# Replacing two-microsecond fences by waits at the first work on a buffer, in an eight-core hybrid attention kernel

## The diff under test

- `enter` and the epochs are gone. `place` now looks, for every buffer, at the buffers that had the same bytes before, and notes (`claims`) at the first operation of each engine on the new buffer the planned time by which those are done. Only at these operations does the engine wait (`claim`), for TensorE, ScalarE and VectorE up to that time, and for GpSimd only where the old buffer is one of `ku`, `kw`, `cs` (their lifetimes are stretched by 20 us in the plan).
- Two lifetimes that share bytes have to lie 1.5 us apart in the plan, in place of a whole epoch between them. Of the placements that fit, all 400 trials are looked at and the one with the fewest tight successions is taken.
- The swaps `kw` and `ky` are planned 6 us longer, so that what waits for them is placed later in the lists. TensorE's first work, and that of ScalarE and VectorE, is planned from 12, 19, 24 or 26 us on by role, not from 9 us. The look-ahead and the choice of the copying engine have new constants.
- Before phase 3 the planner no longer finishes all pending work (`self.due(True)`); the closing sums of the last query blocks are placed among the output matmuls. Each output tile still waits for the blocks that it needs.

```diff
-BEGIN, LATE, MB_US = 9.0, .2, 2.95
-TUNE = ((6, 6, 1.2, 3, 8, 4), (6, 0, 1.2, 3, 8, 6), (6, 0, 2.6, 4, 5, 6), (6, 2, 2.6, 4, 6, 6))
+POOLS = ("ku", "kw", "cs")
+APART = 1.5
+BEGIN, PARTED, LATE, MB_US, SWAP = 9.0, (12.0, 19.0, 24.0, 26.0), .2, 2.95, 6.0
+TUNE = ((10, 6, 1.2, 3, 7, 6, 1.0), (8, 0, 1.2, 3, 8, 6, 1.0), (10, 0, 2.6, 4, 5, 6, 1.0), (8, 2, 2.6, 4, 6, 6, 0.6))
...
-        self.busy = {e: [] for e in ENGINES}
+        self.busy = {e: [(0.0, PARTED[role])] if e in ("act", "dve") else [] for e in ENGINES}
...
-        self.now = BEGIN
+        self.now = PARTED[role]
...
-        t = self.load("sp", t, ("kw", u), "kw%d" % (u % 2), [ku, kw], 4)
+        t = self.load("sp", t, ("kw", u), "kw%d" % (u % 2), [ku, kw], 4, 0.0, SWAP)
...
-        self.load("sp", t, ("ky", u), "ky%d" % (u % 2), [kx, ky], 2)
+        self.load("sp", t, ("ky", u), "ky%d" % (u % 2), [kx, ky], 2, 0.0, SWAP)
...
+        ends["act"] += self.copy
...
-        self.due(True)
         self.load_fin()
...
+            while not all(("yA", 3, u) in self.end for u in self.units_in(k)):
+                self.now = max(self.now, min(x[0] for x in self.coming))
+                self.due()
+            self.due()
             there = max(self.end["yA", 3, u] for u in self.units_in(k))
             for c in range(2 if half else 4):
                 job = ("out", i, c)
+                self.due()
...
-        near = {n: [m for m in nbytes if not (ep[m][1] + 2 <= ep[n][0] or ep[n][1] + 2 <= ep[m][0])] for n in names}
+        near = {n: [m for m in names if not (span[m][1] + APART <= span[n][0] or span[n][1] + APART <= span[m][0])] for n in mine}
...
+        self.claims = {}
+        for n in before:
+            for eng in ("act", "dve", "pool", "sp"):
+                if before[n] and (n, eng) in self.first:
+                    op = self.first[n, eng][2]
+                    t = max(span[m][1] for m in before[n])
+                    p = max([span[m][1] - 20.0 for m in before[n] if m[:2] in POOLS], default=0.0)
+                    x = self.claims.get((eng, op), (0.0, 0.0))
+                    self.claims[eng, op] = (max(x[0], t), max(x[1], p))
...
-def enter(R, w, k):
-
-    if k >= 1:
-        for x in ("pe", "act", "dve", "pool"):
-            w.wait_ge(x, R.passed[x][k - 1])
+def claim(R, w, eng, op):
+
+    t, p = R.claims.get((eng, op), (0.0, 0.0))
+    for x in ("pe", "act", "dve"):
+        w.wait_ge(x, R.passed(x, t))
+    w.wait_ge("pool", R.passed("pool", p))
...
         k = op[0]
-        if k == "epoch":
-            enter(R, w, op[1])
-        elif k == "sq":
+        claim(R, w, "act", op)
+        if k == "sq":
```

More of the change, by code:

```diff
@@ L118, in __init__ @@
         self.coming = []
-        self.size, self.span = {}, {}
+        self.size, self.span, self.first = {}, {}, {}
         self.landed, self.drawn = {}, {}
         self.end = {}
-        self.ahead, self.mem, self.spread, self.nh, self.gates, self.late = TUNE[role]
+        self.ahead, self.mem, self.spread, self.nh, self.gates, self.late, self.copy = TUNE[role]
         self.copier, self.nq, self.qps, self.qp_at, self.qp_end = {}, 0, {}, [], []
@@ L144, in slot, with lives @@
         return s
-    def lives(self, on, a, b):
+    def lives(self, on, a, b, eng, op):
         for name in on:
@@ L149, in lives @@
             self.span[name] = (min(a, x), max(b, y))
+            self.first[name, eng] = min(self.first.get((name, eng), (a, self.seq, op)), (a, self.seq, op))
     def put(self, eng, ready, op, dur, on=(), ticks=1):
@@ L155, in put, with load @@
         self.list[eng].append((s, self.seq, op, ticks))
-        self.lives(on, s, s + dur)
+        self.lives(on, s, s + dur, eng, op)
         self.end[op] = s + dur + LATE
         return s + dur + LATE
-    def load(self, eng, ready, op, sem, on=(), n=1, mb=0.0):
+    def load(self, eng, ready, op, sem, on=(), n=1, mb=0.0, more=0.0):
         s = self.slot(eng, ready, .06 * n if eng == "sp" else .5 * n)
@@ L168, in load @@
         d = mb * MB_US
-        t = a + (2 * d if 2 * d <= both else d + both / 2) + .1 * n
+        t = a + (2 * d if 2 * d <= both else d + both / 2) + .1 * n + more
         if mb:
             self.line[eng] = t
-        self.lives(on, s, t + 1.4)
+        self.lives(on, s, t + 1.4, eng, op)
         self.end[op] = t + 1.4
@@ L206, in pe @@
         self.list["pe"].append((self.now, self.seq, job, 1))
-        self.lives(on, self.now, self.now + cost)
+        self.lives(on, self.now, self.now + cost, "pe", job)
         self.now += cost
@@ L1176, in number @@
             self.list[eng].sort(key=lambda x: x[:2])
-        self.bound = [t for t in EPOCHS(self)]
         self.tick = {e: {} for e in ENGINES}
-        self.passed = {e: [] for e in ENGINES}
-        self.order = {}
-        self.count = {}
+        self.order, self.ticked, self.count = {}, {}, {}
         for eng in ENGINES:
-            k, at, out = 0, 0, []
+            at, self.order[eng], self.ticked[eng] = 0, [], []
             for key, _, op, ticks in self.list[eng]:
[L1185 to L1189, removed]
+                self.order[eng].append(op)
                 if op in self.drawn:
@@ L1196, in number, with passed @@
                     self.tick[eng][op] = at
[L1197 to L1200, removed]
+                    self.ticked[eng].append((key, at))
         self.place()
-    def epoch_of(self, key):
-        return sum(key >= b for b in self.bound)
+    def passed(self, eng, t):
+        return max([at for key, at in self.ticked[eng] if key < t], default=0)
     def place(self):
         names = [n for n in self.size if n in self.span]
-        ep = {n: (self.epoch_of(self.span[n][0]), self.epoch_of(self.span[n][1])) for n in names}
+        for n in names:
+            if n[:3] == "xo_":
+                self.span[n] = (self.span[n][0], self.stop)
+        for n in names:
+            if n[:2] in POOLS:
+                self.span[n] = (self.span[n][0], self.span[n][1] + 20.0)
         nbytes = {}
@@ L1213, in place @@
             nbytes[n] = (int(np.prod(shape[1:])) * (2 if dt == BF16 else 4) + 31) // 32 * 32
-        names = [n for n in names if n not in FIXED]
+        span = self.span
+        mine = [n for n in names if n not in FIXED]
         here = {n: FIXED[n] for n in FIXED if n in nbytes}
-        near = {n: [m for m in nbytes if not (ep[m][1] + 2 <= ep[n][0] or ep[n][1] + 2 <= ep[m][0])] for n in names}
+        near = {n: [m for m in names if not (span[m][1] + APART <= span[n][0] or span[n][1] + APART <= span[m][0])] for n in mine}
         rnd = np.random.RandomState(3)
-        top = None
+        best = None
         for trial in range(400):
-            c = (1, 5, 20, 60, 200)[trial % 5]
+            c = (1, 5, 20, 60, 200)[trial % 5] * 2.0
             f = 0.0 if trial < 5 else .4
-            g = {n: nbytes[n] ** (1 + trial // 5 % 2) * (ep[n][1] - ep[n][0] + c) * rnd.uniform(1 - f, 1 + f) for n in names}
+            g = {n: nbytes[n] ** (1 + trial // 5 % 2) * (span[n][1] - span[n][0] + c) * rnd.uniform(1 - f, 1 + f) for n in mine}
             at = dict(here)
-            for n in sorted(names, key=lambda n: -g[n]):
+            for n in sorted(mine, key=lambda n: -g[n]):
                 a = 0
@@ L1230, in place @@
                 at[n] = a
[L1231 to L1245, removed]
+            top = max(at[n] + nbytes[n] for n in at)
+            before = {n: [m for m in names if at[m] < at[n] + nbytes[n] and at[n] < at[m] + nbytes[m] and span[m][1] <= span[n][0]]
+                      for n in mine} if best is None or top <= SBUF1 - SBUF0 else {}
+            tight = sum(max(0.0, 8.0 - span[n][0] + max(span[m][1] for m in before[n])) for n in before if before[n])
+            key = (max(top, SBUF1 - SBUF0), tight)
+            if best is None or key < best[0]:
+                best = (key, at, before, top)
+        _, self.at, before, self.top = best
+        self.claims = {}
[7 more added lines that the diff above has]
+                    self.claims[eng, op] = (max(x[0], t), max(x[1], p))
 class Waits:
@@ L1307, in tensor @@
         k = op[0]
-        if k == "epoch":
-            continue
         for x, y in R.before.get(op, ()):
@@ L1791, in vector @@
         k = op[0]
-        if k == "epoch":
-            enter(R, w, op[1])
-        elif k == "gain":
+        claim(R, w, "dve", op)
+        if k == "gain":
             _, u, kc = op
@@ L2125, in gpsimd @@
         k = op[0]
-        if k == "epoch":
-            enter(R, w, op[1])
-        elif k == "xs":
+        claim(R, w, "pool", op)
+        if k == "xs":
             _, u, q = op
@@ L2203, in sync @@
         k = op[0]
-        if k == "epoch":
-            enter(R, w, op[1])
-        elif k == "gv":
+        claim(R, w, "sp", op)
+        if k == "gv":
             e.dma_start(out=M.t["gv"][:, :], in_=dr["gv"][:, :]).then_inc(S["gv"], 16)
```

## What the kernel has to compute

```python
h = rms_norm(x, g_in)                                  # x is (2, 4096, 2048)
(c_q, c_kv, k_pe, z_mla, q_swa, k_swa, v_swa, z_swa, q_mem, z_mem) = split_cols(h @ w_in, IN_SIZES)
# A: 8 heads, low-rank q and kv, rotary key shared by the heads, block-causal over 64-frame chunks
y_mla = mla_attention(c_q, c_kv, k_pe, g_q, g_kv, w_uq, w_ukv, cos, sin) * jax.nn.silu(z_mla)
# B: a band of 128 keys and the own chunk, 8 heads on 2 key heads, sinks, relative bias
y_swa = swa_attention(q_swa, k_swa, v_swa, sinks, rel_table) * jax.nn.silu(z_swa)
# C: 4 heads over 256 fixed memory tokens
y_mem = memory_attention(q_mem, rms_norm(mem, g_mem), w_mem_kv) * jax.nn.silu(z_mem)
y = jnp.concatenate([y_mla, y_swa, y_mem], axis=-1) @ w_out
return rms_norm(x + y, norm_final)
```

## Baseline

| | us |
|---|---|
| time, median of 3 runs | 792.78 (786.42 to 800.12) |
| the profiled execution | 783.89 |
| its span, slowest core (core 5, role 3) | 782.3 |
| spans of role 3 (cores 1, 5) | 777.7, 782.3 |
| spans of role 2 (cores 3, 7) | 769.0, 760.9 |
| spans of role 1 (cores 2, 6) | 754.0, 757.9 |
| spans of role 0 (cores 0, 4) | 706.0, 704.8 |
| core 5: TensorE, ScalarE, VectorE, GpSimd busy | 669.4, 454.4, 411.3, 60.5 |
| core 5: DMA out of HBM, into HBM | 111.51 MB, 6.29 MB |

### Profiler output for the unedited kernel

The page is one execution under the profiler, slowest core; times in us unless marked ns, Lnnn a source line. Parts: engine busy times, 40 slices in busy tenths (PEclk is TensorE's granted clock), DMA queues, the critical chain, the costliest instruction groups (busy, mean ns, idle before and its releaser), DMA issues.

```text
span 782.3 us, 14696 instructions; the slowest of 8 cores (704.8 to 782.3 us)
## 1 busy us (share of the span) xinstructions
PE 669.4 (86%) x4259; PEld 361.2 (46%) x4259; DVE 411.3 (53%) x665; ACT 454.4 (58%) x620; POOL 60.5 (8%) x103
## 2 busy tenths in 40 slices
PE   0479988677988779388998999999999999889995
PEld 0136663333454535155553466446545634634442
DVE  0347546455563444344755576656755677734334
ACT  0334545637454547475467888888888887612221
POOL 2201221020213020101000000000000000000000
PEclk9999998999989989789999999999999999989998
DMA  8890996546766968824000000000000199223422
GB/s 210 168 211 23 215 179 108 106 82 134 180 138 121 193 128 191 168 41 85 3 0 22 1 2 17 6 2 1 22 1 2 26 205 239 72 108 115 154 108 108
DMA packets 22307, 76.19 MB, mean 97 GB/s; under 512 B 3640, under 2 KB 6712, under 8 KB 19904
## 3 DMA queue, kind: packets, MB, share of 16 engines
q0 software_dynamic: 11904, 52.21, 34.4%
q1 hardware_dynamic: 10304, 22.85, 8.7%
HBM read 111.51 MB, written 6.29 MB: 151 GB/s over the span
## 4 chain that ended last, share of the span: by engine, by line
PE 67%; DMA 9%; issue 7%; DVE 6%; ACT 6%; SPq 1%; POOL 1%; ACTq 1%; DVEq 0%; POOLq 0%
PE psd L1304 67%; DMA kw_r<-ku_r 5%; DMA xms_r<-xm 2%; ACT sq_r L1622 1%; DMA xr_r<-xu 1%; SPq L2222 1%; DVE z_r L1788 1%; DMA qv_r<-qu_r 1%; ACT pmb_r L1738 1%; ACTq L2332 1%; DVE acc_r L1788 1%; DVE qt_r L1788 1%; DVE K_r L2025 1%; ACT ze_r L1673 1%; ACT ze_r L1671 1%
## 5 line engine op out<-in xcount | busy, mean ns | idle before, releaser
L1738 ACT ACTIVATE pmb_r<-psd 128x1024 bf16<-128x1024 f32 x180 | 172.6, 1010 | 16.9 <-PE psd L1304 15.4
L1304 PE MATMUL psd<-x_r,w_r 128*128 128x512 bf16 (+1 forms) x896 | 161.3, 337 | 3.5 <-ACT pw_r L1706 2.8
L1304 PEld LDWEIGHTS psd<-x_r,w_r 128*128 128x128 bf16 x896 | 89.3, 101 | 69.1 <-issue 15.8
L1304 PE MATMUL psd<-Qn_r,K_r 128*128 128x256 bf16 (+2 forms) x496 | 107.1, 320 | 0.2 <-ACT rim_r L1598 0.2
L1304 PE MATMUL psd<-pmb_r,V_r 128*128 128x256 bf16 (+2 forms) x496 | 91.4, 318 | 0.1
L1788 DVE TENSOR_TENSOR p_r<-pmb_r,pmb_r 128x1024 bf16<-128x1024 bf16 x80 | 54.6, 689 | 62.0 <-ACT pmb_r L1738 51.8
L1622 ACT ACTIVATE sq_r<-xr_r 128x1024 bf16<-128x1024 bf16 (+1 forms) x49 | 48.1, 989 | 31.3 <-PE psd L1304 16.0
L1788 DVE TENSOR_TENSOR qt_r<-qt_r,sq_r 128x1024 bf16<-128x1024 bf16 (+1 forms) x63 | 39.8, 631 | 49.2 <-ACT sq_r L1622 26.8
L1304 PEld LDWEIGHTS psd<-pmb_r,V_r 128*128 128x128 bf16 x496 | 48.0, 98 | 28.5 <-issue 0.6
L1304 PEld LDWEIGHTS psd<-Qn_r,K_r 128*128 128x128 bf16 x496 | 40.9, 98 | 41.2 <-issue 29.8
L1304 PE MATMUL psd<-Qp_r,kpy_r 64*128 64x256 bf16 (+2 forms) x248 | 55.5, 319 | 2.1 <-DVE K_r L2025 1.6
(11 more groups left out here) (158 smaller groups left out, 882.2 us busy)
## 6 DMA issues: line engine op xcount, KB each, us to landing
w_r<-wti POOLq DMA_DIRECT2D x28, 512.0 KB, 11.7
xr_r<-xu POOLq DMA_DIRECT2D x12, 1024.0 KB, 12.6
wo_r<-wo POOLq DMA_DIRECT2D x4, 2048.0 KB, 21.5
xo_r<-xo SPq DMA_DIRECT2D x6, 1024.0 KB, 5.9
out<-xo_r SPq DMA_DIRECT2D x10, 512.0 KB, 2.7
xs_r<-xu POOLq DMA_DIRECT2D x4, 1024.0 KB, 16.4
w_r<-wmk POOLq DMA_DIRECT2D x8, 512.0 KB, 8.9
wkv_r<-wkv POOLq DMA_DIRECT2D x4, 512.0 KB, 18.9
```

The costliest lines, as they stand in the source:

```text
L1304: return e.matmul(out, lhsT=l, rhs=r, start=s0, stop=s1, skip_group_check=True)
L1738: e.activation(out=M.t[R.ring("pmb", n)][:, :, 0:c], in_=M.two(R.bank["front", n][0], c), func=AF.Exp, scale=MLA_SCALE).then_inc(S["act"], 1)
```

## On the chip

New time over old: 0.938, so faster.

Measured beside each other, the kernel takes 739.56 us (median of 4 runs) and the kernel before 789.6 us. The ratio is 0.938, with a 95% interval of 0.929 to 0.947: 6.2 percent faster, some 50 us.

What follows compares the result with a forecast made beforehand. TensorE was taken to bound the kernel, held up by other engines in 100 to 400 us. Gains of 25 (idle), 5 (clock), 2 (attention) and 4 us (last sums) made 36: 757 us against 792.8, range 735 to 785.

Steps and rivals of the forecast that it cites:

- The place and the link: 100 to 400 us: a row swap lands late, GpSimd waits 9.4 us, ScalarE stands 6.1 us behind GpSimd's rotary product.
- The idle time recovered: 100 to 400 us, slowest core: a little under half of TensorE's 56 us idle comes back, 25 us.
- the clock: 100 to 400 us: fewer gaps raise the granted clock from 0.91 towards 0.96, estimated 8 us, of which 5 counted.
- the later planning of the swaps: Row swaps: planning them 6 us later keeps loads from standing behind GpSimd's product; no separate size given.
- The last sums and the attention: Last sums amid the outputs give 4 us at the pause before phase 3; attention gives 2 us of its 3 percent idle.
- Who ends last: End of kernel: role 2, 13 us shorter than role 3 before, with two thirds of its idle time, does not hold the end above 757 us.
- The way to the other side: Without the common pace engines drift, late claims and load waits restore idle time, weight loads collide with inputs: 800 us.

## Review

### Why the prediction was right, and where it was off

The forecast was 757 us, within 735 to 785; the kernel took 739.6 us against 789.6, inside the range and near its fast end. Of its sum of 36 us, 25 stood for stops of TensorE behind the fences, 5 for a higher clock, 2 for the attention and 4 for the last sums.

The main cause: the common fences turned the planner's errors into stops of TensorE. Every 2 us of planned time ScalarE, VectorE, GpSimd and the DMA queue engine waited for everyone's work up to the epoch before. The plan was wrong in two places that the runs show, the landing of the row swaps and the start of TensorE. The gain comes from taking away the fences or from mending the plan, and each alone gives three quarters of it: with the new waits alone under the old plan the kernel took 750.4 us against 787.9, and with the new plan alone under the old fences 750.0. Both together took 739.6 against 789.6. By the ratios that is 4.5, 4.5 and 6.2 percent.

**The place and the link were right.** The forecast put the stops between 100 and 400 us, where GpSimd stands for a late swap and ScalarE stands behind GpSimd. The trace before has the whole chain at 312 to 331 us: the last load of a swap landed 12.7 us after its issue, and GpSimd then stood for 11.6 us, ScalarE for 10.9, VectorE for 12.0 and TensorE for 11.2. After the change GpSimd still stands 10.8 us for the same swap, while no other engine waits for it, and the waits of ScalarE and VectorE for it, 62 us in sum over both engines on core 5, are gone.

**The idle time recovered was sized well.** The forecast counted a little under half of 56 us there, 25 us, and 56.4 less 30.5 is 25.9 us. These are fixed times from the start and the attention begins 45.6 us earlier after, so the stage holds some other work; the start of the first product with V is the cleaner number, and it moved from 415.7 to 370.1 us.

**The step that failed in size is the clock.** The forecast let the granted clock rise from 0.91 to 0.96 between 100 and 400 us, called that 8 us and counted 5. Its own figures give more: 240 busy us at 0.91 would take some 12 us less at 0.96, by estimate. The clock rose to 0.98 there, from 0.958 to 0.987 over the span, and TensorE's busy time over the whole span of core 5 fell from 669.4 to 654.1 us, 15.3 us, for the same work. The row of the long stop shows why gaps cost twice: after 11.2 us of standing, two products of 512 columns took 1.01 us, where two of the same width took 0.59 us just before the gap. The granted clock was 0.50 behind the gap (1.2 GHz) and 1.00 before it (2.4 GHz). The Trainium skill, in TensorE: Matmul & The Clock Gate, section "HAM oscillation — how this bites in real kernels", describes a loop in which waits for loads let the clock fall back, so that the work behind each wait starts slow; the trace agrees for a wait on VectorE, with 1.01 against 0.59 us.

**A term was left out: the start.** The forecast read 1.7 us of idle time in 50 to 100 us and took the stage as full. But between 30 and 50 us TensorE of core 5 was busy only 13.5 us of 20, and 30 to 100 us gave back 8.2 us. There the plan let TensorE begin from 9 us on, and on the chip its first product came at 27.3 us. Under the fences VectorE therefore waited for TensorE's products before it made the next operands, which need none of them, and TensorE for VectorE: three gaps of 2.1 to 2.2 us. With the start times alone changed in the kernel before, the groups of products moved together, the gaps shrank to 1.2 and 0.6 us and the kernel took 769.6 us against 785.9. With the fences gone and the old start times kept, TensorE was busy for all of 30 to 100 us too: here as well the fences made the plan's error cost.

**That the stops come from the fences was half of it, and the one link less.** The forecast saw one link, everybody behind GpSimd, and laid all of the stops that it counted to it. With GpSimd alone taken out of the fences, the kernel took 772.3 us against 787.9, so that link by itself is worth 15.6 us; the rest of the 37.5 us lies in the fences between the other engines, with the new placement of buffers that came along and was not tried alone. The forecast took the later planning of the swaps for an aid to the loads. With that alone, and all fences kept, the kernel took 762.9 us against 785.9: 23 us, more than the link. GpSimd's wait for the swaps fell from 105.3 to 15.1 us and the waits of ScalarE and VectorE for its product from 62 to 18.3 us, since in the plan the product stands later and the fences that name it come later as well. The swaps themselves did not get faster in the new kernel: one load took 1.8 to 12.7 us to landing on core 5 before (median 4.3), 1.8 to 13.3 after (median 6.3). The Trainium skill, in DMA: Bandwidth & Descriptors, section "Anatomy of one DMA", gives some 2.0 us as the fixed cost of a transfer, for GpSimd's path. The row swaps of the queries (`qu`) here come by another path, the queue engine's, and mostly while few other loads run (DMA share 0.04 at 400 to 500 us); their median is 2.0 us, close to that figure. The swaps of the keys (`ku`) come while the DMA engines are 60 percent busy, and that figure does not cover them.

**The last sums and the attention were counted fairly.** The forecast had 4 us for the pause before the outputs and 2 us for the attention. The pause was 5.0 us on core 5 and 3.3 on core 2 (TensorE waiting for VectorE's last sum) and is gone. With the pending work finished ahead of the outputs again three runs took 740.8 to 742.7 us, against 736.0 to 742.0 in four runs with it spread: 3.4 us more in the mean, near the 4 of the forecast but with overlapping ranges. From the first product with V to the first output product core 5 went from 272.5 to 264.9 us, 7.6 us in all.

The sum for core 5 closes: idle time of TensorE down by 8.2 us at 30 to 100 us, by 25.9 us at 100 to 400 us, by 7.3 us behind that and up by 1.2 us before 30 us, busy time down by 15.3 us, together 55.5 us, and the span went from 782.3 to 726.8 us.

**Who ends last was missed.** The forecast asked whether role 2 would hold the end, and it does not (714.6 us). Role 1 does: core 2 went only from 754.0 to 740.5 us. In this execution 14 of core 5's 55 us therefore do not reach the metric (740.5 less 726.8); in three others the slowest core of role 1 ended only 2 to 5 us behind that of role 3, so most of the gain does reach it. The waits of ScalarE and VectorE for the rotary product before the change were 20.2 us on core 2, against 62 on core 5, so role 1 had less to gain. Its longest stop has nothing to do with the fences. In TensorE's timeline of core 2, first before and then after the change:

```profile
241.27 0.59 PE L1304 MATMUL psd<-qtm_r,ones_r 128*128 128x256 bf16 x2 [10.06 <-DVE qtm_r L1788]
```

```profile
235.24 0.59 PE L1317 MATMUL psd<-qtm_r,ones_r 128*128 128x256 bf16 x2 [13.18 <-DVE qtm_r L1798]
```

In the chain of waits of both kernels that stop is made of loads of the memory tokens, one after the other because they share one buffer: each is issued when VectorE has read the one before. Of the new kernel:

```profile
214.52 7.02 DMA xms_r<-xm
...
222.90 9.67 DMA xms_r<-xm
```

**The way to the other side did not come.** The feared drift, with late waits and colliding loads, would have shown as more idle time of TensorE; on core 5 it fell by 40 us, and all eight cores got shorter.

What stays open: on core 5 the later swaps alone bring the first product with V forward by 25.6 us, the start times alone by 14.9, and the whole plan under the fences by 26.2, not by their sum. Its time gains 37.9 us all the same, near the sum of 23 and 16. In part that is the last sums amid the outputs, which give 6.9 us between the first product with V and the first output product, and in part that with the later swaps alone core 1 ended 6 us after core 5; why the two cures overlap so far in phase 1 was not followed up. Nor was the new placement of buffers tried apart from the new waits.

### What to carry to other kernels

A common fence makes the error of one estimate everybody's wait. Before asking what a fence costs, ask which planned duration is furthest from the trace: mending that one number, 6 us on a swap that takes up to 12.7 us, gave nearly half (23 of 50 us) of what rewriting all the waits and the plan gave. When two changes cure the same stops from two sides, try each alone before adding up their gains: here 37.5 and 37.9 us make 50, not 75. And a gain on the slowest core is worth only as much as the next role allows.

### What the runs showed of the hardware that was not expected

A single load of 16 or 32 KB within SBUF took between 1.8 and 12.7 us to land while the DMA engines were some 60 percent busy (core 5, kernel before), and the same kind of load, of 32 or 64 KB, 1.8 to 3.5 us from 353 us on, where they were mostly quiet (share 0.04 at 400 to 500 us). Idle gaps of TensorE of up to 11 us cost clock as well as time: behind the longest the granted clock was 0.50, and over the same work the busy time fell by 15.3 us when 40 us of idle time were taken out of the span.
